# Reordering VectorE's work at the end of a feed-forward turn in a hybrid retention / S5 block, with one group of buffers placed at other addresses

### What is the reference?

```python
D_MODEL = 2048; SEQ = 256; D_FF = 5632
h = rmsnorm(x, norm_mix_g)
proj = h @ w_in                                  # 2048 x 5120
y_ret = retention_group(q, k, v, g, ret_gn_g)    # q, k, v, g, u are slices of proj
y_ssm = s5_group(u, ...)
x = x + concatenate([y_ret, y_ssm]) @ w_out
h = rmsnorm(x, norm_ffn_g)
x = x + (silu(h @ w_gate) * (h @ w_up)) @ w_down   # the loop that the change touches
out = rmsnorm(x, norm_final_g)
```

### What does the change do?

Two things. In a turn of VectorE's loop, the subtraction that makes the low part of the third down-projection chunk (`loop_low(d + 2, j)`) moves from ahead of `first_sums` and `last_sums` to behind them. And the group of overlaid buffers that holds `wbT`, `cl_extra`, `dec`, `sT`, `sB_hi` and `sB_lo` is allocated later, so that it lies at higher addresses in SBUF, and the groups that came after it lie lower; sizes and contents stay the same.

```diff
@@ -214,16 +214,6 @@
         m = overlay(
-            [("wbT", [P, 2, BG, P], F32)],
-            [("cl_extra", [P, BG, LOC + 1, CH], F32)],
-            [("dec", [P, 2, SEEN], F32), ("sT", [P, 2, SEEN], F32)],
-            [("sB_hi", [P, 2, 4, P], F32R), ("sB_lo", [P, 2, 4, P], F32R)],
-        )
-        for part, x in enumerate((m["sB_hi"], m["sB_lo"])):
-            s_mixed[part] += [x[:, i] for i in range(2)]
-        wbT, dec, sT = (m[k] for k in ("wbT", "dec", "sT"))
-        cl_extra = m["cl_extra"][:]
-        m = overlay(
@@ -256,9 +246,18 @@
         sb("to_128", [P, 16])
+        m = overlay(
+            [("wbT", [P, 2, BG, P], F32)],
+            [("cl_extra", [P, BG, LOC + 1, CH], F32)],
+            [("dec", [P, 2, SEEN], F32), ("sT", [P, 2, SEEN], F32)],
+            [("sB_hi", [P, 2, 4, P], F32R), ("sB_lo", [P, 2, 4, P], F32R)],
+        )
+        for part, x in enumerate((m["sB_hi"], m["sB_lo"])):
+            s_mixed[part] += [x[:, i] for i in range(2)]
         for part in range(2):
             s_mixed[part].append(s_last[part][:])
-        cl_slots = [cl[:, i] for i in range(CBUF)] + [cl_extra]
+        wbT, dec, sT = (m[k] for k in ("wbT", "dec", "sT"))
+        cl_slots = [cl[:, i] for i in range(CBUF)] + [m["cl_extra"][:]]
@@ -1511,9 +1510,9 @@
                 loop_low(d, j)
                 ffT_low(j + 1)
                 loop_low(d + 1, j)
-                loop_low(d + 2, j)
                 first_sums(j)
                 last_sums(j)
+                loop_low(d + 2, j)
                 loop_low(d + 3, j)
                 ff(j + 2)
```

### What did one profiled run look like?

One profiled execution on the slowest core, in us unless ns is written; L12 is line 12 of the kernel. 1 busy time (PEld: TensorE's weight loads), 2 busy tenths in 40 slices (PEclk: granted clock), 3 DMA queues, 4 the chain that ended last, 5 costly groups with the idle time before them and its releaser, 6 DMA issues.

```text
span 1086.5 us, 15708 instructions
## 1 busy us (share of the span) xinstructions
PE 1073.3 (99%) x5356; PEld 884.9 (81%) x5356; DVE 978.0 (90%) x1086; ACT 612.5 (56%) x758; POOL 190.5 (18%) x322
## 2 busy tenths in 40 slices
PE   9999999999999999999999999999999999999997
PEld 7778778888988888778888888888888888888876
DVE  7999998754885697999999999999999999999996
ACT  7569544445753565555556455565646465555644
POOL 7130134320100320302030301103030300303010
PEclk9999999999999999999999999999999999999999
DMA  9884588865665677757675766757676665767663
GB/s 360 289 234 148 176 236 246 254 209 151 214 211 188 192 230 216 228 178 243 212 220 193 223 209 192 230 197 230 201 220 202 213 225 177 235 212 220 203 216 117
DMA packets 123803, 232.18 MB, mean 214 GB/s; under 512 B 12017, under 2 KB 19569, under 8 KB 123121
## 3 DMA queue, kind: packets, MB, share of 16 engines
q1 hardware_dynamic: 113392, 215.10, 61.7%
q0 software_dynamic: 9952, 15.62, 5.4%
q10 hardware_dynamic: 416, 0.92, 0.2%
HBM read 218.09 MB, written 5.11 MB: 205 GB/s over the span
## 4 chain that ended last, share of the span: by engine, by line
PE 72%; DVE 19%; issue 3%; DMA 3%; ACT 2%; DVEq 0%; POOL 0%; SPq 0%; POOLq 0%; ACTq 0%
PE ps L1807 30%; PE ps L1771 29%; DVE w_lo L955 4%; PE ps L1798 3%; PE ps L1791 3%; PE ps L1795 3%; DVE w_lo L961 3%; DMA raw<-in_w_in 2%; DVE mix_lo L1343 2%; DVE mix L1332 1%; DVE mix L1335 1%; DVE wb L1088 1%; DVE wb L1086 1%; ACT w_hi L559 1%; DVE wb_t L1087 1%
## 5 line engine op out<-in xcount | busy, mean ns | idle before, releaser
L565 ACT ACTIVATE w_hi<-raw 128x1024 fp32r<-128x1024 f32 (+1 forms) x166 | 150.1, 928 | 156.5 <-PE ps L1807 81.3
L559 ACT ACTIVATE w_hi<-raw 128x1024 fp32r<-128x1024 f32 x135 | 142.7, 1060 | 153.4 <-DMA raw<-in_w_in 50.8
L955 DVE TENSOR_TENSOR w_lo<-raw,w_hi 128x1024 fp32r<-128x1024 f32 x136 | 164.0, 1221 | 62.5 <-ACT w_hi L559 61.6
L439 POOL DMA_DIRECT2D ff_moved<-ff_turned x184 | 97.0, 535 | 597.0 <-DVE ff_turned L1386 539.3
L961 DVE TENSOR_TENSOR w_lo<-raw,w_hi 128x1024 fp32r<-128x1024 f32 (+1 forms) x166 | 170.9, 1055 | 4.3 <-ACT w_hi L565 4.1
L574 ACT ACTIVATE mix_hi<-mix 128x1024 fp32r<-128x1024 f32 x100 | 103.9, 1056 | 25.4 <-DVE mix L1332 15.4
L1343 DVE TENSOR_TENSOR mix_lo<-mix,mix_hi 128x2048 fp32r<-128x2048 f32 x50 | 114.2, 2284 | 0.0
L565 ACT ACTIVATE w_hi<-raw_more 128x1024 fp32r<-128x1024 f32 x82 | 84.3, 1052 | 35.3 <-PE ps L1807 18.3
L961 DVE TENSOR_TENSOR w_lo<-raw_more,w_hi 128x1024 fp32r<-128x1024 f32 x82 | 97.4, 1218 | 2.1 <-ACT w_hi L565 2.1
L1771 PE MATMUL ps<-w_hi,ffT_hi 128*128 128x512 f32 x320 | 86.7, 393 | 1.4 <-DVE x L1401 1.2
L1771 PE MATMUL ps<-w_hi,ffT_lo 128*128 128x512 f32 x320 | 85.6, 389 | 0.0
(11 more groups left out here) (376 smaller groups left out, 2279.7 us busy)
## 6 DMA issues: line engine op xcount, KB each, us to landing
raw<-in_w_in SPq DMA_DIRECT2D x79, 512.0 KB, 5.3
raw<-in_w_gate SPq DMA_DIRECT2D x68, 512.0 KB, 4.0
raw<-in_w_up SPq DMA_DIRECT2D x68, 512.0 KB, 4.6
raw<-in_w_down SPq DMA_DIRECT2D x46, 512.0 KB, 4.4
raw_more<-in_w_down SPq DMA_DIRECT2D x42, 512.0 KB, 4.2
raw<-in_w_out SPq DMA_DIRECT2D x32, 512.0 KB, 4.2
raw_more<-in_w_gate SPq DMA_DIRECT2D x20, 512.0 KB, 4.6
raw_more<-in_w_up SPq DMA_DIRECT2D x20, 512.0 KB, 5.6
```

Of the source, the lines that this page charges most:

```text
L439: eng.dma_start(moved[32 * b:32 * b + 32, :, a].rearrange("p t k j -> p t (k j)"), turned[32 * a:32 * a + 32, b].rearrange("p t k j -> p t ...
L559: nc.scalar.activation(w_hi[:, n % SPL], raw[:, n % RAW], ACT.Copy).then_inc(S["high_done"], 1)
L565: nc.scalar.activation(w_hi[:, c % SPL, at], raw_of(c)[:, at], ACT.Copy).then_inc(S["high_done"], 1)
L955: tt(w_lo[:, n % SPL], raw[:, n % RAW], w_hi[:, n % SPL].bitcast(F32), ALU.subtract).then_inc(S["low_done"], 1)
```

### How fast was the old version?

| | before |
|---|---|
| median of 3 runs (lowest to highest) | 1088.87 us (1088.36 to 1090.8) |
| the profiled execution: time / span | 1088.36 us / 1086.5 us |
| granted TensorE clock, share of full speed | 0.999 |
| TensorE matmul busy | 1073.3 us (99%) |
| VectorE busy | 978.0 us (90%) |
| ScalarE busy | 612.5 us (56%) |
| GpSimd busy | 190.5 us (18%) |
| chain that ended last: TensorE / VectorE | 72% / 19% |
| line 1360, once in each of the 10 turns, first and last start | 479.7 / 1038.0 us |
| loads of w_gate and w_up into `raw`, issue to landing | 4.0 and 4.6 us |

### What was expected?

The prediction took TensorE to bound the feed-forward loop, with VectorE close beside it. It summed 10 turns x (0.5 lost - 0.12 given back) = +3.8 us, giving about 1092.8 us, range 1090.3 to 1095.3.

### Did it help?

The edit cost 0.57% of the run time.

The changed kernel takes 1095.41 us (median of 6 runs, 1094.53 to 1096.65), beside 1089.11 us before (6 runs, 1088.28 to 1090.8): a ratio of 1.0057, 95% interval 1.0044 to 1.007. It is slower by 6.3 us. The profiled execution took 1094.16 us, with a span of 1092.2 us and the granted clock at 0.999, as before; that is 5.8 us above the profiled execution of before (5.7 us by the spans). TensorE's matmuls are busy for 1078.0 us in place of 1073.3.

The account below looks back on a forecast made before the run.

Parts of the forecast that it names:

- What bounds the loop: Feed-forward loop: TensorE sets the time, 99% busy, with VectorE (90% over the span) running nearly without a gap beside it.
- The way to the other side: VectorE is the true limit, D2's wait is under 0.1 us, a 0.2 us stall a turn goes: about 1087 us; chance faster 0.04.
- The third chunk's subtraction, put behind the four adds, comes too late: Down projection, third chunk: subtraction 4.38 us after the first add, weight load 0.6 us late, about 0.5 us a turn lost.
- What comes back: Seventh down-projection chunk: TensorE's small stall is hidden by its own delay, worth 0.24 us, nearer 0.15; the sum used 0.12.
- The moved overlay changes addresses only; I count zero: Buffer group allocated later in SBUF: only its addresses change, counted as zero time.
- The earlier SiLU gains nothing: Gate activation starts 0.85 us earlier, VectorE's 0.27 us wait before line 1283 goes, but `ff` starts where it did.
- the later refill costs nothing: Third chunk's buffer: refill asked for some 4.6 us later, transfers land in about 4 us, so no new wait.

### Why was the prediction wrong?

The prediction was 1092.8 us with a range up to 1095.3; the kernel took 1095.41 us. The direction was right, one term of the sum was wrong. (Its 1088.87 + 3.8 is 1092.7 and not 1092.8; nothing hangs on that.)

The main cause of the measured +6.3 us has two parts. The larger is TensorE's late start of the third down-projection chunk: 0.57 us in each of nine of the ten turns, of which 0.19 us comes back. The other is the new place of the tiles `sB_hi` and `sB_lo`, which are loaded into TensorE as stationary operands, at bytes 187520 to 195711 of a partition: 0.28 us a turn of slower matmuls. By the starts of the matmuls that is +3.4 and +2.5 us over nine turns; the tenth gains 0.2 us, and the loop as a whole is 5.75 us longer in the profiled executions, which differ by 5.8 us.

- **What bounds the loop** (TensorE, with VectorE close behind): right. A gate/up and down turn is 62.07 us, of which TensorE waited 0.19 us; in nine of ten turns what delayed TensorE, beyond this, went into the time. The way to the other side, that VectorE is the true limit, TensorE's new wait stays under 0.1 us and the kernel gets faster, is not borne out: the wait is 0.67 us in the turn shown.
- **The third chunk's subtraction, put behind the four adds, comes too late**: right, and nearly in size. Forecast was a subtraction 4.38 us behind the first add, a weight load 0.6 us late and 0.5 us lost. In the trace it starts 4.38 us behind the first add (601.17 to 605.55), the weight load goes at 606.82 after 0.67 us of idle time, and 0.57 us is lost a turn. With the order alone changed the kernel took 1091.99 us beside 1088.89, +0.27% with an interval of 0.17 to 0.36%, that is +2.9 us; the forecast for this part, with what comes back, was +3.8.
- **What comes back** (0.12 us a turn, as TensorE's small stall at the seventh of the eight down-projection chunks is hidden by its own delay): right in kind and somewhat low; its own working, too, gave nearer 0.15. All waits of chunks four to seven vanished, 11.07 to 10.88 us, 0.19 us a turn. That the net of 0.38 us a turn was met is luck: the loss and what comes back were both 0.07 us too low. And it was counted ten times, where the last turn loses nothing, as it already had 1.2 us of another wait.
- **"The moved overlay changes addresses only; I count zero"**: this is the step that failed. With the addresses alone changed the kernel took 1090.67 us beside 1088.89, +0.15% with an interval of 0.05 to 0.24%. The matmuls with `sB_hi` as stationary operand rose from a median of 389 ns to 397 (moving `w_hi`) and 404 (moving `w_lo`), and a gate/up unit of 21 matmuls that uses `sB` takes 4.88 us in place of 4.76. When another such tile, `sA`, was put at these addresses and `sB` left low, `sA` showed 404 ns and `sB` 389, so the place makes it. With the stationary tiles `h2B`, `sC` and `sD` high, they were slower too. Without this term the forecast would have held: the order alone gave 1091.99 us, inside its range.
- **Why the two parts alone don't add up to the whole** (+2.9 and +1.6 us, against +6.3): each alone spends the same slack. Before, chunks four to seven waited 0.19 us a turn for VectorE. The late start alone uses up all of it, the slower matmuls alone 0.10 us of it; together it can be used once. By the turns: +0.38 alone, +0.18 alone, +0.66 together, and 0.38 + 0.18 + 0.10 = 0.66. Over the loop of the profiled executions it is +3.2, +1.4 and +5.75 us. This stands on the traces; the run times alone, with intervals of 1.9 to 3.9, 0.5 to 2.6 and 4.8 to 7.6 us, could not show it.
- **The earlier SiLU gains nothing, and the later refill costs nothing**: right. In the changed kernel VectorE waited for a transfer of w_up once in the loop, 0.6 us, as before (0.9 us). The multiply by up begins without a wait, but 6.65 us behind the first add (601.17 to 607.82) in place of 5.86, as one subtraction more stands between the two. Counted from the first down-projection matmul it starts where it did, as forecast: 6.85 us behind it, 6.91 before.

The Trainium skill, page "SBUF — State Buffer", section "Who interferes with whom", gives TensorE two independent SBUF read ports, one for the moving operand and one for weight loads, and says that in the sharing of ports it never waits on anyone. The traces agree as far as they go: units on a high-placed tile lost the same 0.12 us at two different points of the turn, beside different work of the other engines. The cost followed the address, not the neighbours.

What stays open: where in the SBUF the slower part begins (between byte 166400, where the last tile that ran at full speed ended, and 171136, the end of what the first slow unit read of `h2B_hi`), and what in the chip makes it. A moving operand was not slower at bytes 166400 to 182783 (`mix_hi` before: a median of 389 ns); above that none was tried.

### What carries over to other kernels?

When TensorE runs back to back, the place of its stationary operands is part of the tuning: here a unit with its tile high in the SBUF lost 0.12 us in 21 matmuls of 512 columns, some 6 ns each and 15 at most, too little to show as a wait. Look for it in the minimum and median of one tile's matmuls, and in the distance between the starts of equal units. When two delays share one slack, measured alone each looks cheaper than it is; add them up stage by stage, not from two run times.

### What did the runs show of the hardware that was not expected?

In a mixed unit of 21 matmuls of 128x512, 12 of them with stationary operands from bytes 187520 to 195711 of the partition, a matmul is followed by the next after about 232 ns on average in place of 227; the unit takes 4.88 us against 4.76. The first slow one is the matmul just ahead of the first on the high tile: its own operands lie low, and the weight load from the high tile runs beside it (231 to 234 ns to its successor, in place of 227). After such a unit the next still runs slower for its first matmuls (by 0.02 us in all). With stationary operands from 169088 upwards the same is seen. Nothing in the waits shows it: the profile books TensorE as busy all the while.
